# Memory keys, values and weight products computed inside the last attention tile of a decoder layer

### What is the reference?

```python
x = layer_norm(x, in_norm_g, in_norm_b)                      # D = 1024
q, k, v, c_val, c_gate = split(x @ w_in)
att = diff_attention(q, k, v, lam, slopes)                   # 4 heads, causal, 8192 keys
glu = c_val * sigmoid(c_gate)
c = causal_depthwise_conv(glu, conv_w, conv_b)               # 31 taps, 512 channels
c = silu(layer_norm_per_group(c)) @ w_pw + b_pw
mix = concatenate([rms_norm(att), c]) @ w_o
x = layer_norm(ALPHA * x + mix, ln1)
kc, vc = split(mem @ w_kv_mem)                               # 256 memory tokens
p = softmax((x @ w_q_mem) @ kc.T / 16)                       # 4 heads of 256
x = layer_norm(ALPHA * x + (p @ vc) @ w_o_mem, ln2)
x = layer_norm(ALPHA * x + (silu(x @ w_gate) * (x @ w_up)) @ w_down, ln3)   # d_ff = 2816
```

### What does the change do?

The products' steps leave iteration 0 and become pieces of the last attention tile, at fixed units of it. The keys' and values' weights are cast to bf16 beforehand like the others, and all operands are loaded during that tile into space that the attention has given up (the queries' and keys' weights, the keys of heads 0 and 1, the buffers of x). All copies out of PSUM are VectorE's. The results go to DRAM and come back through the ordinary rings of slabs. Small constants are loaded at the start of the kernel; clearing the convolution's input moves from VectorE to GpSimd; the first slabs of the second phase and its rows are loaded before the attention ends. In iteration 0 two convolutions stand ahead of the first normalisation, and its transposes have a bank each (`ct_bank`).

```diff
+def weight_pieces():
+    at = {}
+    def put(first, step, parts):
+        for i, part in enumerate(parts):
+            at.setdefault(first + int(i * step), []).append(part)
+    put(12, 1, [("mt", 0, dt, 0, 1) for dt in range(8)])
+    put(20, 1.4, [("kc", 0, nt, p, 2) for nt in range(8) for p in range(2)])
+    put(43, 1.2, [("vt", 0, nt, p, 2) for nt in range(8) for p in range(2)])
+    put(78, 2.4, [("qa", hh, dp, 0, 1) for hh in range(4) for dp in range(4)])
+    put(142, 2.2, [("vo", hh, i, 0, 1) for hh in range(4) for i in range(4)])
+    put(178, 0.8, [("po", ct, nh, p, 2) for ct in range(4) for nh in range(2) for p in range(2)][:16])
+    put(200, 2, [("bp", 0, nh, p, 4) for nh in range(2) for p in range(4)])
+    return at
...
+            if J == NQT - 1:
+                plan[u] += WEIGHT_PIECES.get(s, [])
...
     if a is None:
-        wide = 2
-        front = [("mtp", dt) ...] + [("kc", nt) ...] + [("vt", nt) ...]
-        front += [("po", ct) for ct in range(4)] + [("bp",), ("bq",)]
-        merged = [("qa", hh, g) for hh in range(4) for g in range(2)]
+        front = []
         back = []
...
+    if a is None:
+        for k, ct in (("conv", 0), ("conv", 1), ("cT", 0), ("cx", 0), ("conv", 2), ("cT", 1), ("cx", 1), ("ct", 0),
+                      ("conv", 3), ("cT", 2), ("cx", 2), ("ct", 1), ("cT", 3), ("cx", 3), ("ct", 2)):
+            mix(k, m, ct)
...
-    if a is None:
-        out.extend(("vo", hh, mt) for hh in range(4) for mt in range(2))
...
 # the loading queue, second phase
-            w.wait_ge(*T.wcast.at("all"))
-            for i in range(NRAW):
-                load_raw(i)
-            h.dma_start(out=id4, in_=id4_d).then_inc(*T.cwin.mark("id4"))
-            h.dma_start(out=colw, in_=colw_d).then_inc(*T.cwin.mark("all"))
...
 # the loading queue, attention
+                if u == FIRST_OF[NQT - 1, 0] + 1:
+                    for j in range(2):
+                        h.dma_start(out=Xa[j], in_=memd[j * 128:(j + 1) * 128, :])
+                    for i in range(8):
+                        h.dma_start(out=kvs[i], in_=kvs_d[i])
+                elif u == LAST_OF[NQT - 1, 0] + 1:      # qmr, 4 slabs
...
+                elif u == LAST_OF[NQT - 1, 1] + 1:      # omr, 4 slabs, then pwT, wol, the bias row
...
+                elif u == LAST_OF[NQT - 1, 2] + 30:     # xT, R[0], 4 slabs of wsm, 4 of wsf, the rows
...
 # VectorE, second phase: before the loop, then inside the step gluh of chunk 0
-            for b in range(2):
-                h.memset(Xc[b], 0.0)
-            h.tensor_tensor(out=Wc, in0=colw..., in1=id4..., op=ALU.mult)
...
+                        w.wait_ge(*T.at1.at(4 * NQT - 1))
+                        h.tensor_tensor(out=Wc, in0=colw..., in1=id4..., op=ALU.mult)
```

More of the change, by code:

```diff
@@ L137, in pieces_of @@
     return out
+def weight_pieces():
[11 more added lines that the diff above has]
+    return at
+WEIGHT_PIECES = weight_pieces()
 def make_plan():
@@ L203, in iteration @@
     p = it - 2 if it > 1 else None
-    wide = 1
     if a is None:
-        wide = 2
-        front = [("mtp", dt) for dt in range(8)] + [("kc", nt) for nt in range(8)] + [("vt", nt) for nt in range(8)]
-        front += [("po", ct) for ct in range(4)] + [("bp",), ("bq",)]
-        merged = [("qa", hh, g) for hh in range(4) for g in range(2)]
+        front = []
         back = []
@@ L243, in iteration @@
     for ct in range(1, 4):
-        fill(front, wide)
+        fill(front, 1)
         if ct > 1:
@@ L248, in iteration @@
         old("lns", p, 3, ct - 1)
-    fill(front, wide)
+    fill(front, 1)
     ffn("r3", a, 2, 3)
     old("lns", p, 3, 3)
-    for ct in range(4):
+    if a is None:
+        for k, ct in (("conv", 0), ("conv", 1), ("cT", 0), ("cx", 0), ("conv", 2), ("cT", 1), ("cx", 1), ("ct", 0),
+                      ("conv", 3), ("cT", 2), ("cx", 2), ("ct", 1), ("cT", 3), ("cx", 3), ("ct", 2)):
+            mix(k, m, ct)
+    for ct in range(4 if a is not None else 0):
         mix("conv", m, ct)
-        fill(front, wide)
+        fill(front, 1)
         mix("cT", m, ct)
@@ L257, in iteration @@
             mix("ct", m, ct - 1)
-        fill(front, wide)
+        fill(front, 1)
         mix("cx", m, ct)
         old("r3", p, 3, ct)
-    fill(front, 1 if a is not None else len(front))
+    fill(front, 1)
     mix("ct", m, 3)
@@ L267, in iteration @@
     mix("wo", m, 0, 1)
-    fill(merged, 4)
     fill(front, 1)
@@ L353, in slabs_ended, with ct_bank @@
     return []
+def ct_bank(m, ct):
+    return 6 if m else ct
 def banks_of(s):
@@ L366, in banks_of @@
     if k == "cT":
-        return [6]
+        return [ct_bank(s[1], s[2])]
     if k == "tp":
@@ L476, in build_program @@
         lnA = AR.alloc([128, NBLK, 2], F32)
+        id4 = AR.alloc([128, 32], BF16)
+        colw = AR.alloc([128, 128], F32)
+        id32 = AR.alloc([128, 128], F32)
         pmark = AR.mark()
@@ L546, in build_program @@
         Wc = AR.alloc([128, 128, 32], BF16)
[L547 to L555, removed]
+        slabs = U[0:128, wmark // 2:wmark // 2 + 16384].rearrange("p (a b) -> p a b", a=8)
+        kvs = [slabs[:, i, :] for i in range(8)]
+        qas = [slabs[:, i, :] for i in range(4)]
+        vos = [slabs[:, 4 + i, :] for i in range(4)]
+        zbf = zba.rearrange("p a b -> p (a b)")
+        memz = zbf[:, 0:2048].rearrange("p (a b) -> p a b", a=2)
+        memT = zbf[:, 2048:4096].rearrange("p (a b) -> p a b", a=8)
+        pos = [zbf[:, 2048 * i:2048 * (i + 1)] for i in range(2)]
+        kcT, vcT = [Xa[i].bitcast(BF16).rearrange("p (a b) -> p a b", a=8) for i in range(2)]
+        brow = Xa[0]
+        raw = {("pwT", 0): KT[0][:, 0:2048]}
+        for i in range(2):
+            raw["wol", i] = KT[0][:, 2048 * (i + 1):2048 * (i + 2)]
+        for i in range(4):
+            raw["qmr", i] = KT[0][:, 2048 * i:2048 * (i + 1)]
+            raw["omr", i] = KT[1][:, 2048 * i:2048 * (i + 1)]
+        bpw = [KT[0][:, 6144 + 512 * i:6144 + 512 * (i + 1)].rearrange("p (a b) -> p a b", a=4) for i in range(2)]
         T = Sigs(*[Sig(st.enter_context(nc.semaphore("s_" + n)), 16 if n in DMA_SIGS else 1) for n in SIG_NAMES])
@@ L635, in build_program, with sp_phase_b @@
         YOUT = (T.y0, T.y1, T.y2, T.y3)
-        def sp_phase_b(h, w):
+        def sp_phase_b(h, w, early=False):
             def load_m(i):
[L639 to L642, removed]
                 h.dma_start(out=Mr[i % NMS], in_=wsm_d[i % NM]).then_inc(*MIN[i % NMS].mark(i))
[L645 to L650, removed]
             def load_f(i):
@@ L665, in load_att @@
             def load_att(ck):
+                w.wait_ge(*T.at0.at(4 * ck + 2))
+                w.wait_ge(*T.at1.at(4 * ck + 3))
                 h.dma_start(out=attT, in_=bass.AP(at_d.tensor, ck * 512, [
@@ L671, in load_rows @@
                     src = bass.AP(rowp_d.tensor, (2 * li + rb) * D, [[0, 128], [1, D]])
-                    if li == 0 and rb and ck:
+                    if li == 0 and rb:
                         w.wait_ge(*T.rowx.at("b"))
@@ L675, in load_rows @@
                     h.dma_start(out=gbt[li % 2][rb], in_=src).then_inc(*(T.g1 if li % 2 else T.g0).mark(ck, li))
+            if early:
+                w.wait_ge(*T.prodw.at("all"))
+                for i in range(NFS):
+                    load_f(i)
+                load_rows(0, 0)
+                load_rows(0, 1)
+                return
             w.wait_ge(*T.pe_pv.at(LASTU))
-            w.wait_ge(*T.at0.at(4 * NQT - 2))
-            w.wait_ge(*T.at1.at(4 * NQT - 1))
             load_att(0)
-            w.wait_ge(*T.wcast.at("all"))
-            for i in range(NRAW):
-                load_raw(i)
-            h.dma_start(out=id4, in_=id4_d).then_inc(*T.cwin.mark("id4"))
-            h.dma_start(out=colw, in_=colw_d).then_inc(*T.cwin.mark("all"))
             for s in SCHED:
@@ L695, in sp_phase_b @@
                         load_f(i + NFS)
[L696 to L726, removed]
+                if k == "lg" and s[2] == 3 and s[1] + 1 < NQT:
                     w.wait_ge(*T.pe_ca.at("lg", s[1], 3))
@@ L762, in spread @@
                         [640, 32], [32 * 640, 4], [1, 640 - j]])).then_inc(*(T.xc1 if ct % 2 else T.xc0).mark(m, ct))
+            w.wait_ge(*T.pe_pv.at(LASTU))
+            w.wait_ge(*T.dve_fin.at("b", NQT - 1, 3))
+            for b in range(2):
+                h.memset(Xc[b], 0.0).then_inc(*T.pool_init.mark("xc"))
             for s in SCHED:
@@ L856, in conv_T @@
                 t.then_inc(*T.pe_ct.mark(m, ct))
[L858 to L865, removed]
             def out_proj(nm, m, li, nh, half):
-                slab_ready(nm, m, 2 * nh + half)
+                w.wait_ge(*m_in(nm, m, 2 * nh + half))
                 sl = rows512(mslab(nm, m, 2 * nh + half))
@@ L933, in fd @@
                         t.then_inc(*T.pe_fd.mark(a, nh, s))
-            def mtp(dt):
-                for j in range(2):
-                    w.wait_ge(*T.dve_mem.at("z", j))
```

(194 more changed lines are left out.)

148 lines of the change are left out of this document (16 added, 132 removed).

### What did one profiled run look like?

How to read it: one execution, slowest core, us unless ns; L and a number is a source line. 1 busy time by engine, 2 the same in 40 slices (tenths; PEclk the granted TensorE clock), 3 DMA queues, 4 the chain that set the end, 5 groups by cost and what they waited for, 6 DMA issues and landing times.

```text
span 3282.0 us, 60262 instructions; the slowest of 8 cores (3265.2 to 3282.0 us)
## 1 busy us (share of the span) xinstructions
PE 2963.9 (90%) x22108; PEld 1519.7 (46%) x22400; DVE 1415.0 (43%) x2550; ACT 1543.6 (47%) x1729; POOL 367.3 (11%) x735
## 2 busy tenths in 40 slices
PE   6888888999999999999678999999999999999996
PEld 2344444455455555555343444444444444444442
DVE  4454433232332212000365547455574655647452
ACT  1456667778798898999232212222112221221220
POOL 1111111111000000000111102020110202002000
PEclk9899999999999999999789999999999999999998
DMA  6213446565110000042245556665676656666443
GB/s 151 71 50 63 96 66 101 63 95 83 43 36 10 19 16 5 3 75 62 86 156 181 178 189 196 219 200 190 199 221 202 188 186 209 201 208 199 161 170 109
DMA packets 200943, 406.66 MB, mean 124 GB/s; under 512 B 56017, under 2 KB 115025, under 8 KB 199634
## 3 DMA queue, kind: packets, MB, share of 16 engines
q1 hardware_dynamic: 148018, 343.06, 32.3%
q0 software_dynamic: 52640, 59.73, 11.3%
HBM read 394.34 MB, written 68.16 MB: 141 GB/s over the span
## 4 chain that ended last, share of the span: by engine, by line
PE 78%; DVE 8%; DMA 5%; issue 5%; ACT 2%; POOL 1%; SPq 0%; DVEq 0%; POOLq 0%; ACTq 0%
PE PS L1505 75%; DMA U<-gls 2%; DMA U<-xkv 1%; PE PS L1515 1%; DMA U<-wsf 1%; PE PS L890 1%; DVE U L1704 1%; DVE U L1169 1%; DVE U L1190 1%; POOL U L1449 1%; DMA xhs<-U 1%; DVE U L1607 1%; DVE U L1719 1%; DVE U L1710 1%; DVE U L1699 0%
## 5 line engine op out<-in xcount | busy, mean ns | idle before, releaser
L1505 PE MATMUL PS<-U 128*128 128x129 bf16 (+4 forms) x20684 | 2862.7, 309 | 135.6 <-DVE U L1687 17.0
L1505 PEld LDWEIGHTS PS<-U 128*128 128x128 bf16 (+2 forms) x20976 | 1420.9, 98 | 1543.5 <-issue 684.1
L1789 ACT ACTIVATE U<-PS,U 128x1024 bf16<-128x1024 f32 (+3 forms) x1152 | 1142.7, 1057 | 256.6 <-PE PS L1505 242.1
L1117 ACT ACTIVATE U<-PS 128x512 f32<-128x512 f32 x176 | 105.0, 597 | 443.9 <-PE PS L1505 443.9
L1332 DVE TENSOR_TENSOR U<-U,PS 128x512 bf16<-128x512 f32 x176 | 120.7, 686 | 232.5 <-PE PS L1505 228.9
L1162 DVE SCALAR_TENSOR_TENSOR U<-U,PS 128x512 f32<-128x512 f32 x192 | 125.4, 683 | 181.6 <-PE PS L1505 181.5
L1687 DVE COPY U<-PS 128x387 f32<-128x387 f32 (+1 forms) x96 | 49.2, 513 | 290.8 <-PE PS L1505 290.4
L1193 DVE SCALAR_TENSOR_TENSOR U<-U 128x1024 f32<-128x1024 f32 x128 | 164.3, 1284 | 14.6 <-DVE U L1190 1.4
L1190 DVE SCALAR_TENSOR_TENSOR U<-U 128x1024 f32<-128x1024 f32 x128 | 163.5, 1277 | 5.2 <-POOL U L794 5.2
L1082 ACT ACTIVATE U<-U 128x1024 bf16<-128x1024 f32 x32 | 39.6, 1238 | 217.2 <-POOL U L801 193.3
L791 POOL TENSOR_SCALAR U<-U 128x1 f32<-128x1 f32 x96 | 21.5, 224 | 1054.0 <-DVE U L1174 1052.7
(11 more groups left out here) (96 smaller groups left out, 1188.7 us busy)
## 6 DMA issues: line engine op xcount, KB each, us to landing
U<-wsf SPq DMA_DIRECT2D x256, 512.0 KB, 4.6
U<-wsm SPq DMA_DIRECT2D x118, 512.0 KB, 5.3
U<-xkv SPq DMA_DIRECT2D x92, 512.0 KB, 5.3
U<-rowp SPq DMA_DIRECT2D x57, 512.0 KB, 6.0
y<-U SPq DMA_DIRECT2D x32, 512.0 KB, 3.6
xs<-U SPq DMA_DIRECT2D x8, 1024.0 KB, 3.9
U<-xs SPq DMA_DIRECT2D x8, 1024.0 KB, 7.3
wsf<-w_gate POOLq DMA_DIRECT2D x11, 512.0 KB, 10.1
```

The costliest lines, as they stand in the source:

```text
L1117: h.activation(out=sg[ft % 2], in_=REG[2 * (ft % 2)], func=AF.Silu).then_inc(*T.act_ffn.mark(a, ft))
L1505: return h.matmul(out, lhsT=lhsT, rhs=rhs, start=start, stop=stop, skip_group_check=True)
L1789: h.activation(out=Pt[u % 3][:, :, q0:512], in_=PSt[u % 2].rearrange("p (a b) -> p a b", a=2)[:, :, q0:512], func=AF.Exp, bias=btab[:, bco ...
```

### How fast was the old version?

| what | value |
|---|---|
| time, median of 3 runs | 3284.32 us (3282.59 to 3284.43) |
| the profiled execution: its time, its span | 3283.52 us, 3282.0 us |
| spans of the 8 cores | 3265.2 to 3282.0 us, clock 0.968 to 0.971 |
| TensorE matmuls, busy | 2963.9 us (90%) |
| ScalarE, VectorE, GpSimd, busy | 1543.6, 1415.0, 367.3 us |
| chain that ended last | TensorE 78%, VectorE 8%, DMA 5%, issue 5% |

### Did it help?

About level: a run takes 0.31% less time than it did.

The change made the kernel a little faster: 3274.26 us median (3269.73 us the lowest) against 3284.79 us of the kernel before in the same comparison; the ratio is 0.9969, with a 95% interval from 0.9958 to 0.9980. That is 10 us, not the 42 that were forecast. In 3 of the 9 executions of each kernel one or both halves of the chip ran at a lower granted clock and the time was 138 us or more longer; the ratio leaves these out.

What follows compares the result with a forecast made beforehand. The prediction took ScalarE to bound the last attention tile and a chain of latencies the second phase's first iteration. Its terms, -42 - 9 - 4 + 13 = -42 us, gave 3242 us, range 3222 to 3260.

Steps and rivals of the forecast that it cites:

- What a piece costs in the attention: Last attention tile: a unit costs about 7% more where pieces run, some 195 of 256 units, adding 13 us.
- The tile as a place bound by ScalarE: Last attention tile, until about 1571 us: ScalarE bounds it, busy 20.00 of 20 us without pieces, TensorE 18.88.
- The first chunk's mixing: Second phase's first iteration, attention's last copy to last group's statistics: 84 us become an estimated 42, removing 42 us.
- The output weights' products before the output projection: Between the last normalisation (1732.3) and the output projection (1741.6): these products leave, saving 9 us.
- The transfers of the next chunk: Next chunk: its transfers no longer queue behind stores, a few us less, 4 in the sum.
- The other side: Pieces stall TensorE, 0.7 us per group, and mixing runs at half clock: tile loses 56 us, near 3292; slower 0.02.

Runs made afterwards that it cites:

- the other kernels of the changed form: The changed kernel with fewer matmuls per piece (ratio 0.9900), with all pieces out of head 0 (0.9967), or with the old order of the convolutions (0.9973).

### Why was the prediction wrong?

The main cause of the measured outcome: the matmuls that left the first chunk's stage had no free TensorE time waiting for them in the last attention tile. The stage became 43.3 us shorter and the tile 29.5 us longer (mean of the 8 cores), and the kernel as a whole 10 us faster. With the same pieces, copies and transfers, but some 28 us of their matmul time left out, the tile lost 23.9 of its extra 29.5 us. Of the 32 us between forecast and measurement, 16.5 lie in the tile, about 10 in the first chunk's mixing and 7 in the chunks behind, less 2 that came out better.

- **What a piece costs in the attention: the step that failed.** The prediction took a price of 7% a unit (one head and one key block) from one window of the tile before (1260 to 1300 us), where ScalarE was busy 37.45 of 40 us beside pieces of the next tile's projections that it called about as dense, and came to 13 us for the tile; it measured 29.5. The pieces were denser than those of the window: the window has 24 matmuls of 512 columns beside 39 exponentials, 0.14 us of columns a unit; the new pieces have 39 us in 195 units, 0.20, and in head 0 (1335 to 1375 us after) 84 matmuls of 256 columns beside 30 exponentials, 0.31. And the window lies in head 3 of its tile, the cheapest place. The same trace, cut by heads, has full units of that tile (without the first eight of each head, which carry the handover from the head before) at 1.21 us in head 0 and 1.09, 1.12 and 1.08 us in the others, against 1.05 us in head 0 and 1.01 in the others of the last tile, which has no pieces: 15% in head 0, not 7%. Head 0 has extra score matmuls, and there a window of before (1340 to 1360 us) already shows both engines full, TensorE 20.00 and ScalarE 20.00 of 20 us. The keys and values of the memory, the densest pieces, were put there and cost 13.8 us, all of the 14 to 15 us that their columns take. Heads 1 to 3 paid 15.8 us for some 25 us of columns.
- **The tile as a place bound by ScalarE.** From 20.00 us of ScalarE beside 18.88 of TensorE, the prediction read room on TensorE, without setting the pieces' own columns, about 39 us, against its gaps. Over the whole tile TensorE was idle for 22.2 of 272.6 us before (mean of the cores), and half of that, 11.0 us, were its waits for the normalisation of a finished head, a few units into the next. The change left 19.7 us idle, 12.1 of them in those waits: the pieces hardly used the idle time. With all pieces moved out of head 0 and spread over the other three, head 0 returned to 70.1 us, the others rose by 32.6 us together, 21.8 us stayed idle, and the time could not be told from that of the change. Whether pieces put into the waits for the normalisation would do better was not run.
- **The first chunk's mixing.** The prediction had 42 us saved up to the last group's statistics, from 84 to 42; on the slowest cores it was 32, and 29.3 in the mean (80.5 to 51.2 us). The mixing alone takes 51.7 us there, not 42: its trips through DRAM stand in the chain with 5.30, 8.85 and 3.48 us, and TensorE waited 13.3 us for the two reads. They had been named and given no price of their own. The next slabs are loaded in the same microseconds (182 GB/s from 1620 to 1640 us); whether they slow the trips was not isolated. The stretch from there to the last normalisation, which was to stay, became 3.0 us shorter (69.3 to 66.3).
- **The output weights' products before the output projection.** Forecast were 9 us. The projection follows the last normalisation by 1.0 us instead of 9.3, and the whole memory attention takes 11.2 us less. This step was right.
- **The transfers of the next chunk.** 4 us less were forecast, because transfers would no longer queue behind stores; 3.3 us more were measured over the next two chunks, and in the other kernels of the changed form between 3.6 and 6.1. With the loading order alone changed in the kernel before it was 0.9. What causes the loss was not isolated.
- **The other side.** The prediction put the way to a loss down to late slabs and to handovers of the single PSUM bank, 0.7 us a group. TensorE waited 1.7 us in the whole tile for those copies and for no slab at all. The mixing was also to run at half clock in that case; its granted clock was 0.74 to 0.86 from 1600 to 1660 us. The loss came from the matmuls themselves.
- **What was overlooked.** Of the stage's gain, 10.0 us needed no moved work. With nothing but the order of the loading queue changed in the kernel before, the two constants (8 and 64 KB) ahead of the attention's output and five raw slabs, and two bias rows (512 KB each as they land) ahead of four slabs of the feed-forward, the ratio was 0.9966 (0.9950 to 0.9983), beside 0.9969 for the whole change. What that order and the moved clearing of the convolution's input would give together, with the products left where they were, was not run.

On the price of a matmul the Trainium skill, in "TensorE: Matmul & The Clock Gate", section "Step-by-step: what each phase is for", says that matmuls that follow each other closely are spaced by their number of columns and not by that number plus the drain; for 512 columns it gives about 216 ns. The trace agrees: 32 of them in 7.08 us, 221 ns each, at a granted clock of 1.00.

### What carries over to other kernels?

Before work is moved beside a stage that another engine seems to bound, take the price from every part of the stage that will carry it, not from its cheapest window, and compare the work's own matmul time with the gaps that TensorE really has there; 18.9 busy of 20 us is nearly full. Work moved from a stage full of waits gains only as much as it was itself on that stage's chain, and may pay most of its time where it arrives: here 29.5 us for about 39 us of matmuls. Look at what the waits are first: where a small constant queues behind large slabs, a change of order cost nothing elsewhere (the tile stayed at 272.5 us). And cut the trace for every core before a wait is counted as a gain: the wait for the bias rows was in the chain of two cores of eight.

### What did the runs show of the hardware?

A 64 KB constant queued behind one transfer of 512 KB and five slabs of 512 KB held the chain for 9.62 us from the time its own issue was reached; issued ahead of them it took 3.00 us. It was also issued earlier: on the way to it the queue's issuing of the five slabs alone had taken 3.77 us. The Trainium skill, in "DMA: Bandwidth & Descriptors", section "Queues, rings and completion order", states that each DMA engine takes up the descriptors of a ring in order; the two runs agree with it.

TensorE shown as busy 20.00 of 20 us does not say how much more it could take: it was so in head 0 before the change with ScalarE at 20.00, and after it with ScalarE at 16.34. Over the tile its busy time grew by 32.1 us (250.4 to 282.4, mean of the cores) for about 39 us of added columns. What told the two apart was the busy time of the engine that depends on it.
